# Inverse roots of three norms as a power on GpSimd instead of a root on ScalarE and a reciprocal on VectorE

## The edit

The inverse root of the twelve rows-of-means (three norms, four token tiles) is computed by two GpSimd instructions on 128x1: an addition of epsilon and a power with exponent -0.5. The square roots on ScalarE and the reciprocals on VectorE of these norms go. The powers stand in GpSimd's program behind the first two subtractions of the gate's weights (p2), and behind the first two of the next projection's weights (p3 and n3, ahead of the loads of the filter's constants). The other norms keep root and reciprocal.

```diff
+POWERED = ("p2", "p3", "n3")
+POWERS = [r for r in RMS if r[0] in POWERED]
+ROOTS = [r for r in RMS if r[0] not in POWERED]
...
+        minus_half = st[:, 13:14]
...
+        def power(pool, n, i):
+
+            mean, rt, rstd = rms_columns(n, i)
+            pool.wait_ge(S["rms_ss"], RMS.index((n, i)) + 1)
+            at = 1 + 2 * POWERS.index((n, i))
+            nc.gpsimd.tensor_scalar(rt, mean, EPS, None, ALU.add).then_inc(S["mask_power"], 1)
+            pool.wait_ge(S["mask_power"], at + 1)
+            nc.gpsimd.tensor_tensor(rstd, rt, minus_half, ALU.pow).then_inc(S["mask_power"], 1)
...
+            nc.gpsimd.memset(minus_half, -0.5)
...
             low_pool(pool, "up", 2)
             low_pool(pool, "down")
-            low_pool(pool, "pgate")
+            low_pool(pool, "pgate", 0, 2)
+            for i in range(NT):
+                power(pool, "p2", i)
+            low_pool(pool, "pgate", 2)
             pool.wait_ge(S["post_x"], 2 * NT)
             pool.dma_start(grow[:, :], grows[2, :, :]).then_inc(S["g_in"], 16)
             low_pool(pool, "in2", 0, 2)
+            for n, i in LATE_GATES:
+                power(pool, n, i)
             second_pool(pool)
...
         def inverse_root(dve, chain, n, i):
 
             mean, rt, rstd = rms_columns(n, i)
-            dve.wait_ge(S["rms_rt"], RMS.index((n, i)) + 1)
+            if n in POWERED:
+                dve.wait_ge(S["mask_power"], 1 + 2 * POWERS.index((n, i)) + 2)
+                return rstd
+            dve.wait_ge(S["rms_rt"], ROOTS.index((n, i)) + 1)
             link(dve, chain, nc.vector.reciprocal(rstd, rt))
             return rstd
...
                 square(act, "p2", i, pair(i))
-                root(act, "p2", i)
...
                 square(act, "n3", i, X[:, i, :])
-                if i != 1:
-                    root(act, "n3", i)
 
             gate(0)
             square_p3(0)
             gate(1)
-            root(act, "p3", 0)
             square_p3(1)
-            root(act, "p3", 1)
             square_n3(0)
             gate(2)
             square_n3(1)
             gate(3)
-            root(act, "n3", 1)
             square_p3(2)
-            root(act, "p3", 2)
             square_p3(3)
-            root(act, "p3", 3)
             square_n3(2)
             square_n3(3)
```

More of the change, by code:

```diff
@@ L145 @@
 SEMS = """p3_prod rms_ss rms_rt half_ss norm_half norm_xn post_mm post_g post_x turned copied_dve copied_act
-w_used w_high w_low rows_low hT_low nsa_hi nsa_lo mla_hi mla_lo mask_in at_rinv at_b at_r at_rc at_acc h_high h_back cols_in x_in0 x_in1 x_in2 x_in3 tab_in g_in decay_in out_st
+w_used w_high w_low rows_low hT_low nsa_hi nsa_lo mla_hi mla_lo mask_power at_rinv at_b at_r at_rc at_acc h_high h_back cols_in x_in0 x_in1 x_in2 x_in3 tab_in g_in decay_in out_st
 dve_chain proj_fm_ev proj_mla_ev proj_v_ev cmp_blocks cmp_gelu cmp_kv cmp_ready mla_stat mla_func mla_norm mla_tr mla_tr_ev mla_up mla_dve mla_act q_rope shift_in qk_in cs_pe cs_act cs_dve at_s at_max at_exp at_tr at_ev_dve at_ev_act at_pv at_o mg_sig mg_ev up_conv up_dve
@@ L1734, in root_inverse @@
                 mean, rt, rstd = rms_columns("n4", i)
-                dve.wait_ge(S["rms_rt"], RMS.index(("n4", i)) + 1)
+                dve.wait_ge(S["rms_rt"], ROOTS.index(("n4", i)) + 1)
                 nc.vector.reciprocal(rstd, rt).then_inc(S["norm_xn"], 1)
@@ L1974, in second_dve @@
                 dve.sem_inc(S["moe_x"], 1)
-                dve.wait_ge(S["rms_rt"], len(RMS) + NT)
+                dve.wait_ge(S["rms_rt"], len(ROOTS) + NT)
                 nc.vector.tensor_copy(last_sum, last_row)
@@ L2070, in _ @@
             pool.memset(mask[:, 0:T - P], 0.0)
-            nc.gpsimd.tensor_copy(mask[:, T - P:T], cs("diag")).then_inc(S["mask_in"], 1)
+            nc.gpsimd.memset(minus_half, -0.5)
+            nc.gpsimd.tensor_copy(mask[:, T - P:T], cs("diag")).then_inc(S["mask_power"], 1)
             for w in range(len(GROUPS)):
@@ L2908, in _ @@
                 if u == GROUPS.index((3, 2)) // 2 * 8:
-                    dve.wait_ge(S["mask_in"], 1)
+                    dve.wait_ge(S["mask_power"], 1)
                 if u:
```

## The program it belongs to

```python
def _rmsnorm(x, g):
    xf = x.astype(jnp.float32)
    y = xf * lax.rsqrt(jnp.mean(xf * xf, axis=-1, keepdims=True) + EPS)
    return (y * g.astype(jnp.float32)).astype(x.dtype)
...
x = x + _rmsnorm((jax.nn.gelu(a) * v) @ w_down[i], g_post_ffn[i])   # norm p2
e = p[i] @ w_ple[i]
gate = jax.nn.sigmoid((x @ w_ple_gate[i]).astype(jnp.float32)).astype(x.dtype)
x = x + _rmsnorm(e * gate, g_ple[i])                                # norm p3
...
h = rmsnorm(x, norm_g)                                              # norm n3
proj = h @ w_in
```

## Where the time went without the edit

| | us |
|---|---|
| three runs | 1558.84, 1558.75, 1555.81 |
| median | 1558.75 |
| span of the profiled execution | 1558.9 |
| TensorE matmuls busy | 1514.9 (97%) |
| VectorE busy | 655.2 (42%) |
| ScalarE busy | 511.1 (33%) |
| GpSimd busy | 468.1 (30%) |
| stretch 776 to 814 (p2, embedding product): TensorE busy | 37.06 of 38.00 |
| stretch 848 to 876 (p3, n3, next projection): TensorE busy | 26.10 of 28.00 |

### Profiler output for the unedited kernel

The page is one execution under the profiler, slowest core; times in us unless marked ns, Lnnn a source line. Parts: engine busy times, 40 slices in busy tenths (PEclk is TensorE's granted clock), DMA queues, the critical chain, the costliest instruction groups (busy, mean ns, idle before and its releaser), DMA issues.

```text
span 1558.9 us, 19374 instructions
## 1 busy us (share of the span) xinstructions
PE 1514.9 (97%) x7619; PEld 1021.1 (65%) x7620; DVE 655.2 (42%) x1100; ACT 511.1 (33%) x913; POOL 468.1 (30%) x247
## 2 busy tenths in 40 slices
PE   8999999999999999999999999999999999999997
PEld 7975667888878888888868777458544343443343
DVE  4156666223643333332243678673633232332334
ACT  4336566222543333322145532524111111111012
POOL 3441125444434444444424345442101000010000
PEclk9999999999999999999999999999999999999999
DMA  8323001222232232222322322247999999999995
GB/s 322 107 97 94 2 1 41 95 95 95 90 112 95 98 105 96 95 95 95 99 78 97 126 68 94 107 192 291 360 430 428 429 418 429 426 428 431 425 420 241
DMA packets 50762, 305.82 MB, mean 196 GB/s; under 512 B 6889, under 2 KB 7145, under 8 KB 38000
## 3 DMA queue, kind: packets, MB, share of 16 engines
q1 hardware_dynamic: 46000, 290.98, 48.2%
q0 software_dynamic: 4096, 11.49, 2.0%
q10 hardware_dynamic: 576, 2.10, 0.3%
HBM read 302.34 MB, written 4.19 MB: 197 GB/s over the span
## 4 chain that ended last, share of the span: by engine, by line
PE 84%; DMA 6%; DVE 5%; ACT 2%; issue 2%; POOL 0%; SPq 0%; DVEq 0%; ACTq 0%; POOLq 0%
PE banks L413 19%; PE banks L1219 13%; PE banks L458 12%; PE banks L416 9%; DMA ring<-experts 6%; PE banks L1263 5%; PE banks L1272 3%; PE banks L438 2%; PE banks L1027 2%; PE banks L2386 2%; PE banks L2467 1%; PE banks L2402 1%; PE banks L885 1%; PE banks L2373 1%; PE banks L886 1%
## 5 line engine op out<-in xcount | busy, mean ns | idle before, releaser
L376 POOL TENSOR_TENSOR arena_r<-ring,arena_r 128x1024 fp32r<-128x1024 f32 x142 | 349.8, 2468 | 421.6 <-ACT arena_r L361 402.2
L361 ACT ACTIVATE arena_r<-ring 128x1024 fp32r<-128x1024 f32 x142 | 149.7, 1059 | 445.8 <-PE banks L416 278.7
L413 PE MATMUL banks<-hT_r,arena_r 128*128 128x512 f32 x640 | 250.0, 391 | 0.0
L413 PE MATMUL banks<-arena_r 128*128 128x512 f32 x640 | 249.1, 389 | 0.0
L1219 PE MATMUL banks<-ring,arena 128*64 128x512 f32 x704 | 225.2, 613 | 13.8 <-DMA ring<-experts 13.8
L458 PE MATMUL banks<-arena_r 128*128 128x512 f32 x784 | 183.5, 389 | 0.6 <-DVE arena_r L403 0.6
L458 PEld LDWEIGHTS banks<-arena_r 128*128 128x128 f32 x784 | 147.1, 188 | 31.6 <-POOL arena_r L376 1.0
L1219 PEld LDWEIGHTS banks<-ring,arena 128*64 128x64 f32 x704 | 70.9, 141 | 146.4 <-issue 145.9
L413 PEld LDWEIGHTS banks<-hT_r,arena_r 128*128 128x128 f32 x640 | 120.2, 188 | 29.0 <-issue 3.4
L413 PEld LDWEIGHTS banks<-arena_r 128*128 128x128 f32 x640 | 120.1, 188 | 25.1 <-issue 0.2
L416 PE MATMUL banks<-hT_r,arena_r 128*128 128x512 f32 x520 | 128.4, 389 | 0.0
(11 more groups left out here) (483 smaller groups left out, 2125.0 us busy)
## 6 DMA issues: line engine op xcount, KB each, us to landing
ring<-stream SPq DMA_DIRECT2D x162, 512.0 KB, 3.3
arena<-experts SPq DMA_DIRECT2D x37, 2048.0 KB, 14.8
ring<-experts SPq DMA_DIRECT2D x35, 2048.0 KB, 15.3
ring<-experts SPq DMA_DIRECT2D x12, 1024.0 KB, 13.7
arena<-experts SPq DMA_DIRECT2D x12, 1024.0 KB, 15.5
arena<-experts SPq DMA_DIRECT2D x21, 512.0 KB, 9.5
ring<-experts SPq DMA_DIRECT2D x12, 512.0 KB, 6.7
hT<-experts SPq DMA_DIRECT2D x8, 512.0 KB, 11.1
```

Source lines behind the costliest of these rows:

```text
L361: nc.scalar.activation(parts(name, m)[:, 0, :], tile(tile_n), ACT.Copy).then_inc(S["w_high"], 1)
L376: nc.gpsimd.tensor_tensor(w[:, 1, :], tile(tile_n), plain(w[:, 0, :]), ALU.subtract).then_inc(S["w_low"], 1)
L413: nc.tensor.matmul(pb[:, bank, :], w[:, 0, k * P:(k + 1) * P], b[:, k, :], start=(k == 0 and part == 0), stop=False)
```

## Expected

The prediction took both places to end on TensorE waiting for a normalised tile. A loss of X - 0.1 and a win of 1.0 - X sum to 2X - 1.1, +0.3 us at X = 0.7: 1559.0 us, range 1555.6 to 1561.8.

## On the chip

The kernel needs nearly the same time, 0.18% more.

| | before | after |
|---|---|---|
| median of 12 runs, us | 1558.49 | 1560.70 |
| lowest to highest, us | 1555.16 to 1559.61 | 1558.88 to 1562.71 |
| ratio of after to before (95% interval) | | 1.0018 (1.0011 to 1.0025) |
| span of the profiled execution, us | 1558.9 | 1557.6 |
| ScalarE instructions | 913 | 897 |

The account below looks back on a forecast made before the run.

Parts of the forecast that it names:

- X: Both places: time from a square's end on ScalarE to the finished inverse root on GpSimd, 0.4 to 1.8 us, likeliest about 0.7.
- First place: Norm behind the down projection: powers queue behind GpSimd's subtractions ending at 791.45, so it loses about X - 0.1 us.
- forecast bound of 0.31 us: Norm behind the down projection: an earlier tile wins at most TensorE's 0.31 us idle before the embedding product.
- forecast sum 2X - 1.1: Net effect of both places: -0.3 us at X = 0.4, +0.3 at 0.7, +2.5 at 1.8.
- rival of a slow routine or a slow first use: Both places: slow power or first use, X near 3 us, about 1564 us; slower in all 0.12.
- Second place: From the last gate to the last scaling, on VectorE: wins 0.4 + 0.6 - X, about 1.0 - X us.
- 0.4 us of reciprocals: Late chain behind the last gate: three reciprocals of 0.17 us, partly overlapped, leave VectorE, winning about 0.4 us in all.
- 0.6 us of root and reciprocal at the end: Last square's end to last scaling: 0.63 us for root and reciprocal, which become X.

## Afterwards

### Why the range held and one term was missing

**The main cause.** The change loses about 2 us in its two places, 0.94 us in front of the embedding product and 1.04 us between the last gate and the next projection (both read from the timelines before and after), and the measured times agree: 1558.49 us before, 1560.70 us after, a ratio of 1.0018 (1.0011 to 1.0025). Two instructions on GpSimd take longer than the root and reciprocal that they replace (1.08 us against 0.63), in the first place they stand behind 7.12 us of subtractions in GpSimd's program, and in the second they are held while VectorE works. The second loss is not a constant: with the late norms alone, and with the whole change but the first norm's powers earlier, the same stretch lost 0.76 us.

**The range and the direction.** The forecast was 1559.0 us, 1555.6 to 1561.8, with "within 0.2%" the likeliest outcome and a net effect of -0.3 to +2.5 us, +0.3 at the X that it took as likeliest (X is the time of an inverse root on GpSimd). The median of 1560.70 lies in the range, and the ratio of 1.0018 is within 0.2%, though its interval reaches beyond. The likeliest effect was too low by 1.7 us against the 1.98 us of the two places. That the range held says little for the sum behind it: from the measured 1558.49 us it allows any effect from -2.9 to +3.3 us, and it held although a term was mis-sized and another left out.

**First place: the step held.** The forecast said that the table load of 1.28 us, the root and the reciprocal look like 1.9 us to win and are not, because GpSimd works in order and the power is queued behind subtractions, so that the place loses X - 0.1. X was 1.08 us, from the end of the subtractions to the start of scaling, and the loss 0.94. With only this norm on GpSimd the place lost the same 0.94 us, and with the powers ahead of the two last subtractions it won 0.47 us. The forecast bound of 0.31 us on such a win, TensorE's idle time, was 0.16 too small: the embedding product can start 0.16 us before the end that the profile gives the matmul ahead of it (791.37 against 791.53 in that run), so the listed idle time is shorter than what there is to win.

**The size of X: too small.** The forecast took 0.7 us as most likely, from 0.4 to 1.8. It worked from a 128x1024 memset and said that no 128x1 operation stood on GpSimd in the trace; four 128x1 memsets stood there, 0.10 to 0.12 us each, though they say little of a power either. An addition took 0.22 us, a power 0.57, and the hand-offs about 0.3 in all, so 1.08 us when nothing disturbs them. That alone moves the forecast sum 2X - 1.1 from +0.3 to +1.1 us. The rival of a slow routine or a slow first use, with X near 3 us, did not appear: the first power took 0.57 us, as every one that was not held.

**Second place: a term was missing.** The forecast said that this place wins 1.0 - X: 0.4 us of reciprocals leave VectorE, and 0.6 us of root and reciprocal at the end become X. At X = 1.08 that would be a loss of 0.1 us; measured are 1.04. The reciprocals did leave, counted from the start of the last gate's sigmoid: VectorE's first scaling behind it came after 3.64 us instead of 3.85. But the power of the third tile then took 1.92 us and the addition of the fourth 1.32 us, VectorE had to wait 0.77 us for a root, and what had been 0.24 us ahead at the third tile's join, its sum with the residual (4.47 us after the sigmoid's start, 4.71 before), of the 0.4 us forecast, was 0.42 us behind at the fourth's (6.52 against 6.10). The last root took 1.25 us against 0.63 before, a further 0.62: 0.45 of that is the size of X, and 0.17 came from its addition, which took 0.40 us beside a scaling of VectorE. The missing term is this holding: the forecast had treated X as a constant, and here it depended on what VectorE did meanwhile. That was shown by making VectorE wait until the fourth tile's root was done: the same addition fell from 1.32 to 0.22 us, and the two joins behind it ended only 0.11 us later although they began 0.96 us later.

The timelines say beside which of VectorE's instructions GpSimd was held: the product with the gate, the gain, the join and the scaling in the second place, which read all their tiles from SBUF. In the first place VectorE's scaling reads one tile from PSUM and one from SBUF, and a power inside it took 0.57 us and an addition 0.22, undisturbed. When the first norm's powers stood ahead of the last two subtractions, two of their additions began inside VectorE's sum with the residual there, which reads two tiles from SBUF, and took 0.90 and 0.64 us. The Trainium skill, page "SBUF — State Buffer", section "Who interferes with whom", states that VectorE and GpSimd share one pair of SBUF ports as an exclusive lock, that a VectorE instruction with two SBUF inputs contends with GpSimd's reads, as one that uses both ports for a single source does, and that one with at most one SBUF input outside such a mode does not. The trace agrees: 1.32 us for the addition beside a join of two SBUF tiles, 0.22 us beside the scaling from PSUM, and 0.40 us for an addition that started inside a scaling of one SBUF tile and ended 0.08 us after it. One pattern stays open in the traces: in the two runs in which the second place lost 0.76 us, an addition that began 0.04 to 0.05 us after the join still took 0.22 us, and the power behind it was held, to 1.38 us.

**What the later loads did.** The change also puts GpSimd's loads of the filter's constants behind the powers (863.82 instead of 858.91), and this cost nothing: the first matmul that reads them came 5.62 us after the projection's first matmul (866.51 to 872.13), against 5.67 before (867.98 to 873.65).

### What to carry to other kernels

Moving a tiny operation off a busy engine is priced by the whole hand-off: here two 128x1 instructions and their semaphores on GpSimd made 1.08 us, against 0.63 us for a root and a reciprocal on ScalarE and VectorE when no table load intervenes. Before such a move, look at what stands ahead of it in the new engine's program (7.12 us of subtractions here), and whether the bound of the win is the other engine's idle time (0.31 us listed, 0.47 us when tried) rather than the time that leaves. On GpSimd, also look at what VectorE does in the same microseconds: beside work that lies wholly in SBUF a 0.22 us instruction can last as long as VectorE's.

### What the runs showed of the hardware

- A 128x1 addition on GpSimd takes 0.22 us and a 128x1 power 0.57 us, the latter also at its first use; three of the twelve powers of the changed kernel were held, to 1.38, 1.43 and 1.92 us, and five of its twelve additions, to between 0.29 and 1.32 us.
- A held addition ended 0.08 us after VectorE's instruction (859.59 against 859.51 for the join). A held power ended 0.42 us after it with the late norms alone (join to 860.41, power to 860.83); the longest one of the changed kernel, 1.92 us beside a gain and a scaling right behind it, ended 0.04 us after the scaling.
- The holding works the other way round too. In the timeline of after, VectorE's first product with the gate starts inside two subtractions of GpSimd and lasts until 1.09 us after their end (840.95), 3.56 us instead of its usual 1.23:

```profile
836.20 4.75 POOL L380 TENSOR_TENSOR arena_r<-ring,arena_r 128x1024 fp32r<-128x1024 f32 x2
838.48 3.56 DVE L2997 TENSOR_TENSOR arena<-arena 128x1024 f32<-128x1024 f32 x1 [26.26 <-ACT arena L2724]
```

- TensorE's granted clock was 0.50 (1.2 GHz) from 110 to 116 us in the execution of before and 1.00 in that of after. Up to there the programs differ in one memset of 0.10 us, and TensorE was busy in both, ahead of the fall with 64 matmuls of 31 columns (from 106.68 us in before, 106.49 in after); eight equal matmuls took 6.00 us in the first and 3.63 us in the second. The fall does not go with the change: over 106 to 117 us the mean was 0.69 in before, 1.00 in after, 0.69 with only the first norm on GpSimd and 1.00 with its powers ahead of the subtractions. A span of one execution is no measure of a change of 2 us.
